# Next pair's squares summed on VectorE, and another order of the first input heads

### Which function is being tuned?

```python
h = rms_norm(x, ln_mix_pre)
gate_b, gate_c, u, v = split(h @ w_in)                  # 4 x 1024 columns
y_conv = per_head_rms(gate_b * conv3_causal(gate_c * u))    # 8 heads x 128
y_pool = per_group_rms((mean_trailing(v) - v) @ pool_w) * pool_scale
x = x + rms_norm(concat(y_conv, y_pool) @ w_out, ln_mix_post)
hf = rms_norm(x, ln_ffn_pre)
x = x + rms_norm((silu(hf @ w_gate) * (hf @ w_up)) @ w_down, ln_ffn_post)
```

### What was edited?

In `gu_fast` of pass 0 ScalarE now squares two chunks in a group (groups 1 to 8 for tile 2, 15 to 22 for tile 3), the first of a tile straight into an f32 accumulator `Tt[7]`. VectorE adds the other 15 to it in the next group, and TensorE does one ones-matmul for each tile over the bf16 result, 2 in place of 32. In the opening tile 1's x gets places of its own, in `XG` and `F1`, and is loaded as soon as the first unit of weights has landed; the third and fourth unit wait until six pairs of its chunks have landed. `SEQ` takes heads 0 and 1 one by one, both tiles of each, in both passes: (0,0), (1,0), (0,1), (1,1). So tile 1's `first_norm` stands whole ahead of step 1, behind the head statistics of step 0.

```diff
@@ -149,7 +149,7 @@
 STD_PLAN, STD_REST = std_plan()
 N_ACC = 3
 J0 = 2
-SEQ = [(par, j) for par in (0, 1) for j in range(J0)] + [(par, j) for j in range(J0, 8) for par in (0, 1)]
+SEQ = [(par, j) for j in range(8) for par in (0, 1)]
 TAIL_PAIRS = [6, 7, 5, 0, 1, 2, 3, 4]
 STEP = {pj: s for s, pj in enumerate(SEQ)}
 POOLED = [s for s in range(16) if SEQ[s][1] % 2 == 1]
@@ -158,6 +158,7 @@
 PST = {n: [s for s in POOLED if YP_AT[s] + 1 == n] for n in range(18)}
 GROUPS = [(kind, f) for f in range(STD_P, 22) for kind in ("g", "u")]
 NG = len(GROUPS)
+NEXT_AT = {n + 14 * t + 1: (t, 2 * n) for t in range(2) for n in range(8)}
 CONV_OUT_AT = [3, 4, 5, 7, 8, 9, 11, 12]
 N_CONV_GU = 24
 
@@ -318,6 +319,15 @@
             t = F0[:, 12 + 4 * n:16 + 4 * n, :] if where == 0 else XG[:, 16 + 4 * n:20 + 4 * n, :]
             return t.bitcast(F32).rearrange("p (k a) b -> p k (a b)", a=2)
 
+        def xo(n, blocks):
+
+            lo = 2 * n
+            t = XG[:, 36 + lo:36 + lo + 2 * blocks, :] if n < 10 else F1[:, lo:lo + 2 * blocks, :]
+            return t.bitcast(F32).rearrange("p (k a) b -> p k (a b)", a=2)
+
+        def x0(t, k):
+            return xs(k) if t == 0 else xo(k, 1)[:, 0, :]
+
         def x1v(i):
             return f32v(XG[:, 2 * i:2 * i + 2, :])
 
@@ -451,7 +461,7 @@
                 def stats(s):
                     for x in PST[s]:
                         pool_stats(p, x)
-                    if s >= 1:
+                    if s >= 1 and (p, s) != (0, 1):
                         head_stats(p, s - 1)
                     for x in YP[s]:
                         pool_mm(p, x)
@@ -513,10 +523,11 @@
                             stats(s)
                             plain(s, 3)
                         continue
+                    if p == 0 and s == 1:
+                        head_stats(p, 0)
+                        first_norm(1)
                     M(s, 0)
                     stats(s)
-                    if p == 0 and s == 1:
-                        first_norm(1)
                     if p == 1 and s == 0:
                         acc_stats("rs3", 0, 1)
                     M(s, 1)
@@ -655,14 +666,11 @@
                     q.wait_ge(dv.sem, dv.at("S3", p, n))
                     q.wait_ge(dv.sem, dv.at("T3", p))
                     product(a, quad(st, 2), xgk(16), False, ("P7", p, n))
-                    if p == 0 and 2 <= n < 34:
-                        t, kc = divmod(n - 2, KC)
-                        b = bank("nx_stat", t, keep=True) if kc == 0 else ps("nx_stat", t)
-                        q.wait_ge(ac.sem, ac.at("nx_sq", t, kc))
-                        ones_mm(b[:], sqv("nx_sq", t, kc), kc == 0, kc == KC - 1).then_inc(
-                            mm.sem, mm.tick(("nx_stat", t, kc), ("sq", "nx_sq", t, kc)))
-                        if kc == KC - 1:
-                            bank_ring.give("nx_stat", t)
+                    if p == 0 and n - 3 in NEXT_AT and NEXT_AT[n - 3][1] == KC - 2:
+                        t = NEXT_AT[n - 3][0]
+                        b = bank("nx_stat", t)
+                        q.wait_ge(dv.sem, dv.at("nx_acc", t))
+                        ones_mm(b[:], sqv("nx_acc", t), True, True).then_inc(mm.sem, mm.tick(("nx_stat", t), ("sq", "nx_acc", t)))
 
             def dn_tile(p, par):
                 for c in range(8):
@@ -742,8 +750,8 @@
                 for kc in range(KC):
                     if kc % 2 == 0:
                         out = sq_take("x_sq", t, kc)
-                        q.wait_ge(x_in[0][kc // 2].sem, x_in[0][kc // 2].at("x", t, kc // 2))
-                        act(AF.Square, out, xs(kc), ("x_sq", t, kc))
+                        q.wait_ge(x_in[t][kc // 2].sem, x_in[t][kc // 2].at("x", t, kc // 2))
+                        act(AF.Square, out, x0(t, kc), ("x_sq", t, kc))
                     else:
                         sq_ring.take("x_sq", t, kc)
                 q.wait_ge(mm.sem, mm.at("x_stat", t, KC - 1))
@@ -979,17 +987,20 @@
                     fin(n, ("c", p, n), 0)
                     q.wait_ge(dv.sem, dv.at("c12", p, n))
                     fin(n, ("b", p, n), 1)
-                    if p == 0 and 1 <= n < 33:
-                        t, kc = divmod(n - 1, KC)
-                        out = sq_take("nx_sq", t, kc, lo=2)
-                        c = next_in[(n - 1) % 4]
-                        q.wait_ge(c.sem, c.at("nx", t, kc))
-                        act(AF.Square, out, nxb((n - 1) % 4), ("nx_sq", t, kc))
-                    if p == 0 and 2 <= n < 34 and (n - 2) % KC == KC - 1:
-                        t = (n - 2) // KC
-                        q.wait_ge(mm.sem, mm.at("nx_stat", t, KC - 1))
-                        if t == 1:
-                            q.wait_ge(rs_io[0].sem, rs_io[0].at("rs_out", 0))
+                    if p == 0 and n in NEXT_AT:
+                        t, lo = NEXT_AT[n]
+                        for kc in (lo, lo + 1):
+                            if kc == 0 and t == 1:
+                                q.wait_ge(rs_io[0].sem, rs_io[0].at("rs_out", 0))
+                            out = Tt[7][:] if kc == 0 else sq_take("nx_sq", t, kc, lo=2)
+                            c = next_in[kc % 4]
+                            q.wait_ge(c.sem, c.at("nx", t, kc))
+                            act(AF.Square, out, nxb(kc % 4), ("nx_sq", t, kc))
+                        if lo == KC - 2:
+                            sq_ring.take("nx_acc", t, lo=2)
+                    if p == 0 and n - 4 in NEXT_AT and NEXT_AT[n - 4][1] == KC - 2:
+                        t = NEXT_AT[n - 4][0]
+                        q.wait_ge(mm.sem, mm.at("nx_stat", t))
                         rsqrt(("nx_stat", t), D, Tt[7][:], ("nx_rs", t))
 
             def evac_dn(p, par, i):
@@ -1047,11 +1058,11 @@
                     if old is not None:
                         src = mm if mm.has("sq", *old) else ac
                         q.wait_ge(src.sem, src.at("sq", *old))
-                    q.wait_ge(x_in[0][kc // 2].sem, x_in[0][kc // 2].at("x", t, kc // 2))
-                    tt(sqv("x_sq", t, kc), xs(kc), xs(kc), ALU.mult, ("x_sq", t, kc))
+                    q.wait_ge(x_in[t][kc // 2].sem, x_in[t][kc // 2].at("x", t, kc // 2))
+                    tt(sqv("x_sq", t, kc), x0(t, kc), x0(t, kc), ALU.mult, ("x_sq", t, kc))
                 q.wait_ge(ac.sem, ac.at("x_rs", t))
                 for kc in range(KC):
-                    stt(xg(t, kc), xs(kc), cst(C_G0 + kc), Tt[t][:], ALU.mult, ("xg", 0, t, kc))
+                    stt(xg(t, kc), x0(t, kc), cst(C_G0 + kc), Tt[t][:], ALU.mult, ("xg", 0, t, kc))
 
             def heads(p, s):
                 par, j = SEQ[s]
@@ -1367,6 +1378,16 @@
                         sums_a(n + 1)
                     if n < NG:
                         sums_b(n)
+                    if p == 0 and n - 1 in NEXT_AT:
+                        t, lo = NEXT_AT[n - 1]
+                        for kc in (lo, lo + 1):
+                            if kc == 0:
+                                continue
+                            q.wait_ge(ac.sem, ac.at("nx_sq", t, kc))
+                            own()
+                            out = sqv("nx_acc", t) if kc == KC - 1 else Tt[7][:]
+                            tt(out, Tt[7][:], sqv("nx_sq", t, kc), ALU.add, ("sq", "nx_sq", t, kc),
+                               ("nx_acc", t) if kc == KC - 1 else ("nx_sum", t, kc))
                     if n >= 1:
                         q.wait_ge(mm.sem, mm.at("P4", p, n - 1))
                         fin(n - 1, ("a", p, n - 1), 2, 0, 2 * GROUPS[n - 1][1] + 1)
@@ -1478,8 +1499,10 @@
                         q.wait_ge(CONV_OF("wd", st[3], i).sem, CONV_OF("wd", st[3], i).at("wd", st[3], i))
                 if PLACE[st] == 0:
                     q.wait_ge(x_in[0][4].sem, x_in[0][4].at("x", 0, 4))
+                elif PLACE[st] == 1:
+                    q.wait_ge(x_in[0][6].sem, x_in[0][6].at("x", 0, 6))
                 elif PLACE[st] < 4:
-                    q.wait_ge(x_in[0][6].sem, x_in[0][6].at("x", 0, 6))
+                    q.wait_ge(x_in[1][5].sem, x_in[1][5].at("x", 1, 5))
                 b = 2048 if size == 4096 else 1024
                 q.dma_start(out=unit(st)[:, 0:size].rearrange("p (a b) -> p a b", b=b),
                             in_=src.rearrange("p (a b) -> p a b", b=b)).then_inc(unit_in[s].sem, unit_in[s].landed(st))
@@ -1597,9 +1620,11 @@
             q.dma_start(out=xhalo[:], in_=xhalo_d).then_inc(halo_in.sem, halo_in.landed(("halo",)))
             for n in range(8):
                 load_x(0, n, 0, "x", 0, n)
+            first = ("in", 0, 0, 0)
+            q.wait_ge(unit_at(first).sem, unit_at(first).at(*first))
             for n in range(8):
-                q.wait_ge(dv.sem, dv.at("xg", 0, 0, 2 * n + 1))
-                load_x(1, n, 0, "x", 1, n)
+                q.dma_start(out=xo(2 * n, 2), in_=xt[1][:, 2 * n:2 * n + 2, :]).then_inc(
+                    x_in[1][n].sem, x_in[1][n].landed(("x", 1, n)))
```

(2 more changed lines are left out.)

### What does the profiler show before the change?

One profiled execution on the slowest core, in us unless ns is written; L12 is line 12 of the kernel. 1 busy time (PEld: TensorE's weight loads), 2 busy tenths in 40 slices (PEclk: granted clock), 3 DMA queues, 4 the chain that ended last, 5 costly groups with the idle time before them and its releaser, 6 DMA issues.

```text
span 2487.0 us, 31150 instructions; the slowest of 8 cores (2479.2 to 2487.0 us)
## 1 busy us (share of the span) xinstructions
PE 2418.3 (97%) x11480; PEld 1094.3 (44%) x11480; DVE 1102.3 (44%) x1655; ACT 648.0 (26%) x1200; POOL 180.5 (7%) x325
## 2 busy tenths in 40 slices
PE   6899999999999999999999999999999999999995
PEld 2344444444444444444444444444444444444442
DVE  4766647445454542112146772654545545300113
ACT  2233444122333231111122334432222222111110
POOL 0000000000000001101101000000000000000110
PEclk9999999999999999999999999999999999999998
DMA  9599599678888887756848626856544444444673
GB/s 214 98 134 131 184 250 205 128 131 148 143 146 143 139 131 196 227 191 190 231 83 136 124 89 237 211 136 107 91 90 86 85 85 87 143 160 148 183 208 97
DMA packets 70436, 369.75 MB, mean 149 GB/s; under 512 B 7696, under 2 KB 10000, under 8 KB 41872
## 3 DMA queue, kind: packets, MB, share of 16 engines
q0 software_dynamic: 47248, 302.53, 59.2%
q1 hardware_dynamic: 23040, 65.23, 8.1%
HBM read 496.19 MB, written 65.54 MB: 226 GB/s over the span
## 4 chain that ended last, share of the span: by engine, by line
PE 91%; DVE 4%; DMA 3%; issue 1%; ACT 1%; SPq 0%; DVEq 0%; POOL 0%; ACTq 0%; POOLq 0%
PE bank L74 91%; DMA F<-xt 2%; DVE XG L86 1%; DMA unit<-wst_in 1%; DVE F L86 1%; DVE F L80 1%; ACT tt L77 0%; DVE unit L80 0%; DVE XG L80 0%; SPq L92 0%; ACT F L77 0%; ACT L77 0%; DVEq L71 0%; DVE tt L80 0%; DVE F L83 0%
## 5 line engine op out<-in xcount | busy, mean ns | idle before, releaser
L74 PE MATMUL bank<-XG,unit 128*128 128x512 bf16 x7360 | 1622.9, 380 | 16.5 <-DVE XG L86 8.4
L74 PEld LDWEIGHTS bank<-XG,unit 128*128 128x128 bf16 x7360 | 719.6, 98 | 891.8 <-issue 32.6
L74 PE MATMUL bank<-F,unit 128*128 128x512 bf16 x3408 | 747.6, 379 | 3.1 <-ACT F L77 2.7
L77 ACT ACTIVATE tt<-bank 128x512 f32<-128x512 f32 (+2 forms) x615 | 366.2, 597 | 1405.3 <-PE bank L74 1259.6
L74 PEld LDWEIGHTS bank<-F,unit 128*128 128x128 bf16 x3408 | 333.2, 98 | 406.1 <-issue 5.2
L80 DVE TENSOR_TENSOR tt<-tt 128x512 f32<-128x512 f32 (+1 forms) x120 | 83.0, 692 | 571.2 <-ACT tt L77 555.0
L80 DVE TENSOR_TENSOR bank<-bank,tt 128x512 f32<-128x512 f32 x152 | 106.3, 700 | 361.8 <-PE bank L74 361.8
L80 DVE TENSOR_TENSOR unit<-unit 128x1024 bf16<-128x1024 bf16 x352 | 229.4, 687 | 31.8 <-PE bank L74 12.1
L80 DVE TENSOR_TENSOR F<-bank,tt 128x512 bf16<-128x512 f32 x138 | 95.2, 691 | 118.4 <-PE bank L74 99.6
L92 POOL DMA_DIRECT2D unit<-wst_gu x92 | 48.7, 529 | 1030.1 <-PE bank L74 1030.1
L77 ACT ACTIVATE F<-bank 128x512 f32<-128x512 f32 x188 | 108.1, 578 | 42.7 <-PE bank L74 34.9
(11 more groups left out here) (46 smaller groups left out, 450.0 us busy)
## 6 DMA issues: line engine op xcount, KB each, us to landing
unit<-wst_gu POOLq DMA_DIRECT2D x92, 1024.0 KB, 10.3
unit<-wd_bf POOLq DMA_DIRECT2D x64, 1024.0 KB, 6.3
unit<-wst_in POOLq DMA_DIRECT2D x32, 1024.0 KB, 11.6
unit<-wo_bf POOLq DMA_DIRECT2D x32, 1024.0 KB, 9.1
unit<-wd_bf POOLq DMA_DIRECT2D x32, 768.0 KB, 5.8
wd_bf<-wst_dn POOLq DMA_DIRECT2D x32, 704.0 KB, 15.5
F<-xt SPq DMA_DIRECT2D x32, 512.0 KB, 11.2
yT<-XG SPq DMA_DIRECT2D x21, 512.0 KB, 6.7
```

Source lines behind the costliest of these rows:

```text
L74: return self.engine.matmul(out, **kw) if self.engine is not None else Nothing()
L77: return self.engine.activation(**kw) if self.engine is not None else Nothing()
```

### How long did it take before?

| | us |
|---|---|
| Time, median of 3 runs (lowest, highest) | 2489.92 (2489.69, 2539.2) |
| Profiled execution, its own time | 2488.56 |
| Span of its slowest core (core 3) | 2487.0 |
| TensorE matmul busy, of that span | 2418.3 (97%) |
| VectorE busy | 1102.3 (44%) |
| ScalarE busy | 648.0 (26%) |
| Chain that ended last | TensorE 91%, VectorE 4%, DMA 3% |

### Did it help?

New time over old: 0.9976, so close to no change.

The changed kernel takes 0.9976 of the time before, with a 95% interval of 0.9968 to 0.9984. Of the 2490.3 us before that is 6.0 us less (4.0 to 8.0 us), so about 2484.3 us. It is a small gain, but clear of the noise, and inside the range that was given.

A forecast was written before the change was run, and what follows sets the result against it. The prediction took TensorE to bound the kernel in both the paired groups and the opening. It summed 2489.9 - 6.5 + 1.5 = 2485 us, with 2479 to 2490 us expected 8 times in 10.

The forecast's parts named there:

- The matmuls, 6.5 us: Paired groups of pass 0: 30 ones-matmuls at 0.216 us each leave TensorE's path, 6.5 us less.
- The additions on VectorE beside it, off the path: Paired groups: 30 additions on VectorE, about 0.69 us each, 1.4 us in a group of some 12 us, none on the path.
- The opening, 1 to 2 us worse: Opening: TensorE idles from 45.4 us to near 60.5 us, then follows the scaling; some 19 us lost against 17 to 18 before.
- the waits for pooled values and for a late unit of weights: Old opening: TensorE lost 2.04 us for pooled values and 2.52 us for a late unit; both should vanish.
- The earlier x of tile 1 gives nothing, because VectorE is late and not the data: Opening: loading tile 1's x earlier gains nothing, since VectorE is late, not the data.
- units that are held back too long: Opening: units three and four, held back behind tile 1's x, could cost 8 us more, ending at 2493 us.
- a low clock through step 1: Opening, step 1: a low clock throughout could cost 8 us more, ending at 2493 us.

### Why the prediction held, and where two of its terms were off

The measured gain of 6.0 us (2490.3 to about 2484.3 us) has one main cause: 30 ones-matmuls left TensorE's path in the paired groups. With that part of the change alone the groups of pass 0 went from 460.39 to 453.96 us on every core, and the kernel took 0.9974 of the time before (0.9963 to 0.9985). The other half alone, opening and order, took 0.9992 (0.9981 to 1.0003).

**The matmuls, 6.5 us.** Forecast as 30 at 0.216 us; measured 6.43 us, 0.214 us each. The price was right because it came from how often matmuls start in a full stretch (1,201 in 259.06 us) and not from the 0.38 us that one of them lasts, which would have given 11.4 us. The Trainium skill, "TensorE: Matmul & The Clock Gate", section "Wait — 56ns, not 53.3ns?", gives 215.7 ns from start to start for 512 columns at the full clock; the trace agrees, with 259.06 us for 1,201 matmuls.

**The additions on VectorE beside it, off the path.** Forecast as 30 at about 0.69 us with no cost to TensorE, and right. In 260 us of the groups VectorE went from 124.43 to 134.25 us of busy time with 14 more instructions, 0.70 us each, and TensorE was busy for 259.06 us of it both times.

**The opening, 1 to 2 us worse.** The forecast was that TensorE stands until tile 1 is normalised, that the first 16 matmuls of step 1 then follow VectorE's scaling, and that in return the waits for pooled values and for a late unit of weights go. All of this came. That step 1 was to start near 60.5 us and started at 60.52 us on core 7 is in part luck: VectorE came to tile 1's squares 0.6 us sooner than forecast and needed 0.7 us longer for them, and over 14 cores the start lies between 58.4 and 62.4 us.

Taken over the cores the term was too small. With the old opening the groups started at 495.3 to 502.6 us, mean 499.1 us, on 24 cores of three executions; with the new one at 499.9 to 504.1 us, mean 502.0 us, on 14 cores of two (those that ran at the full clock up to there). That is 2.9 us more. The forecast had counted the old waits on the slowest core alone, whose groups started at 500.1 us, later than the mean. The late unit, for one, cost 2.52 us there, but over the 24 cores the wait for it was 0 to 2.6 us, 1.4 us in the mean, so there was less to win back. For the latest core of each execution the gap is smaller: 501.0, 502.6 and 502.6 us before, 503.2 and 504.1 us after, in the mean 1.6 us (the latest there is not always the core that ends last).

**The earlier x of tile 1 gives nothing, because VectorE is late and not the data.** The second half was right: with tile 1's squares, statistics and root left out, and the loads as in the change, step 1 started 7.5 us earlier in the mean of 8 cores (on one of them at 53.91 for 61.40 us) and the groups 7.1 us earlier. So the data was there, and the time goes to the norm, which no longer has matmuls beside it. That the earlier load gives nothing is not shown, since no run has the new order with the old loads. In the kernel before VectorE did stand for chunks of x between tile 1's squares (core 3):

```profile
58.26 0.69 DVE L80 TENSOR_TENSOR tt<-F 128x512 bf16<-128x512 f32 x1 [2.30 <-DMA F<-xt]
59.97 0.69 DVE L80 TENSOR_TENSOR tt<-F 128x512 bf16<-128x512 f32 x1 [1.02 <-DMA F<-xt]
```

With the earlier load it no longer stood there.

**What was left out: the second pass.** The order of heads changed in both passes, and the forecast followed it only into the first. It named the late unit there (2.52 us) and did not ask where the same wait stood in pass 1. There VectorE waited 1.7 to 4.9 us for the units of head 2 with the old order, and from the down-projection of pass 0 to the groups of pass 1 it took 741.0 to 745.0 us, mean 742.6 us, on 16 cores. With the new order it took 740.5 us on each of the 30 cores read, also where only pass 1's order was changed and the opening was left as it was (740.51 to 740.54 us). Head 0's units come free one step earlier, and head 2's were sent for at 1288.75 instead of 1307.34 us on core 7, 14.9 us earlier when both are counted from the start of the down-projection before. This gives 2.1 us in the mean, and more on the cores that were last.

So the total was right partly by luck: the opening was counted 1.4 us too small, pass 1's 2.1 us were left out, and the two nearly cancel. In the mean of the cores it is +2.9 - 6.4 - 2.1 = -5.6 us where 1.5 - 6.5 = -5.0 us was forecast.

Two ways to the other side were named, units that are held back too long and a low clock through step 1. The first did not come: with the new opening none of the 14 cores waited for a unit between step 0 and 130 us. The second came in part and cost little. On core 7 the granted clock was 0.50 (1.2 GHz) from 62.5 to 72.0 us and 1.00 from 72.5 us on, after TensorE had stood 2.42 us ahead of step 1 and then run one matmul in 0.66 us. Up to 70.3 us VectorE's scaling set that pace in any case; the few behind it at the low clock came 0.43 us apart. From the start of the 16th matmul of step 1 (70.46 us) to that of the 96th (88.63 us) 18.2 us passed where 80 at 0.216 us take 17.3 us, so the low clock cost some 0.9 us.

What stays open: whether the sums with the new order in pass 1 alone, and the old opening, beat the whole change. They took 0.9968 (0.9955 to 0.9980) against 0.9976 (0.9968 to 0.9984). Open too is what the earlier load of x is worth by itself.

### What carries over to other kernels?

Where one engine is full, price what leaves it by the start-to-start time in that stretch, here 0.214 us a matmul and not the 0.38 us of its row; a sum over partitions by a ones-matmul for each chunk can become elementwise additions on an engine with room and one ones-matmul at the end. When a change alters an order that is used twice, follow it through both uses: here the second pass gave back most of what the first lost. And when all cores run the same program, read a stage on several of them before pricing its waits, since the core that ended last may be the one that was unlucky there.

### What did the runs show of the hardware that was not expected?

The same program with the same weights waits differently on the 8 cores: with the old order VectorE's wait for head 2's unit was 2.0 to 2.4 us on four cores and 4.1 to 4.9 us on the other four of one execution, and the stretch followed it (741.3 to 741.7 and 743.4 to 745.0 us). Where no wait was left, the stretch was equal to 0.04 us on all 30 cores read. So in this stretch loads that came just too late made the cores differ, and the matmuls did not; why a load lands later on one core than on another is not shown. On the four of 16 cores where TensorE then stood longest (1.98 to 2.66 us) its granted clock fell to 0.50 behind the wait, and the wait was paid a second time.

Two squares in one group make ScalarE wait for two chunks of x there. On one core of the changed kernel (core 6) that showed once, ScalarE first and then PE:

```profile
608.14 0.63 ACT L77 ACTIVATE tt<-F 128x512 bf16<-128x512 f32 x1 [5.00 <-DMA F<-xt]
```

```profile
609.91 31.24 PE L74 MATMUL bank<-XG,unit 128*128 128x512 bf16 x141 [1.96 <-ACT tt L77]
```

A chunk landed 5.00 us after ScalarE was ready to square it, and PE stood 1.96 us; its paired groups took 456.09 us instead of 453.97. The DMA engines were over 0.9 busy there on many slices, and a 256 KB chunk took 19.6 us from issue to landing (median of that stretch). The same wait, of 1.4 and 1.5 us, stands on two cores of the kernel without tile 1's norm: 3 of the 30 cores read with the new sums, and none of the 16 with one square a group. So the additions are free, but two squares in a group are not always.
